# Keys of the two wide blocks: 32x32 turns on VectorE and moves inside SBUF in place of TensorE transposes

## Chip, cores and metric

The kernel runs as one launch on the 8 cores of one Trainium2 chip; no core speaks to another, and each recomputes the recurrence state that precedes its own frames. The metric is the device time of the slowest core in microseconds (us). Everything is float32; a product of two float32 arrays is made of three TensorE matmuls (high by high, high by low, low by high), so each operand is split into a high part (ScalarE) and a low part (VectorE).

## Reference

One layer of an encoder trunk with an HGRN2 recurrence as token mixer and a SwiGLU channel mixer:

```
h = rmsnorm(x) * g_mix
q, f, i, g = split(h @ w_in)
fg = lb + (1 - lb) * sigmoid(f);  k = 1 - fg;  logf = log(fg)
o, state = chunked scan of (q, k, i, logf)      # state' = diag(decay) state + k^T i
x = x + (rmsnorm(o) * silu(g)) @ w_out
x = x + (silu(rmsnorm(x) @ w_gate) * (rmsnorm(x) @ w_up)) @ w_down
```

x has 2048 + 64 frames of 1024 features. The other states of the reference (retention, convolution, attention caches) are passed through.

## The kernel before, in words

**Three stages.** Each core owns 264 frames. *Stage one* goes over the frames before its own, newest first, in groups g = 0 to 4: three single blocks of 256 frames and two wide blocks of 512 (`SINGLES, DOUBLES = 3, 2`). Each group has 8 products, one for each 128 of the 1024 key features; J = 8g + m counts them from 0 to 39, so the wide blocks are J = 24 to 39. *Stage two* ("key sums") multiplies the keys, frames on partitions, with the frames themselves in 7 block products of 7 units each; u counts these 49 units, and a unit is 12 matmuls of 512 columns. *Stage three* handles the core's own frames: projections, chunk scan, output, SwiGLU.

**One product J of stage one.** `forget(g, m)` on TensorE: 24 matmuls into one of five banks (`F_BANK`). `normed` on VectorE (line 1289) scales the bank by the rows of 1/rms into `fn`, of which there are two buffers. `sigmoid` on ScalarE (line 951). `decay` on VectorE: lines 1295, 1302 and 1304, a running product over the frames. `decayed_keys` on GpSimd (lines 1750 to 1753): differences of that product, which are the decayed keys, features on partitions. `turn_keys` on TensorE (line 505): one 128x128 transpose for each 128 frames, two in a single block and four in a wide one. `keep_keys_turned` on ScalarE (line 964): copies each into `kraw`, frames on partitions, scaled by the frame's 1/rms. `turned_after(J)` says up to which product the transposes have gone when J's matmuls are issued; the last three stand in stage two (`LATE_TURNS`).

**Order.** Each engine works through one list, written out by hand. In VectorE's list for J come: normed(J), splits of the frames of the next group, decay(J-1), and for the last products `combine_keys` (line 1350), `keys_low` (line 1313) and `frames_low` (line 1321). In ScalarE's: sigmoid(J), squares of frames (line 905, `SQUARE_IN`), the factors 1/rms by table loads, Ln and Exp (`FACTORS_IN`), a diagonal of them (line 926, `LAY_IN`), `keep_keys_turned`, splits of the next frames, `keys_high` (line 981), `frames_high` (line 999), and the rows of 1/rms (line 932, `ROWS_IN`). TensorE spreads the diagonal to rows (`spread_factors`, line 475) after the products in `SPREAD_AFTER`, and for block 3 that is after J = 22. Unit u of stage two waits for `frames_low(u)` and, in every second unit, for `keys_low`; `frames_high` and `frames_low` run three units ahead (`AHEAD = 3`) in rings of four buffers. SyncE's list holds all loads; `load_frames(u)` (line 1857) brings the frames of unit u.

Of the kernel before, what the change touches and what calls it, by code (L numbers as in the profile page):

```python
# [176 lines left out]
def hybrid_layer(nc, x_pre, x_own, x_tok, w_all, small, state_in, y_t, state_mid, state_end,  # L177
# [24 lines left out]
    region_k_end = top[0]  # L202
    region_m = top[0]
# [5 lines left out]
    k_dec, region_raw_end = place("k_dec", [P, 4, WIDE])  # L209
# [43 lines left out]
    x_wide_hi = then("x_wide_hi", [P, KT, WIDE], F32R, start=region_m + 4 * (2 * KT * TB // 2 - 4 * WIDE), end=region_m + half_m)  # L253
    x_wide_lo = then("x_wide_lo", [P, KT, WIDE], F32R, start=region_m + half_m + 4 * (2 * KT * TB // 2 - 4 * WIDE), end=region_m_end)
# [86 lines left out]
    k_dec_ready, carry_ready = sem("k_dec_ready"), sem("carry_ready")  # L341
    t_done, t_kept, kt_hi_ready, kt_lo_ready = sem("t_done"), sem("t_kept"), sem("kt_hi_ready"), sem("kt_lo_ready")
# [109 lines left out]
    with nc.Block() as block:  # L452

        @block.tensor
        def _(pe):
# [52 lines left out]
            def sums_bank_free(n, d):  # L508
# [6 lines left out]
                elif n == 1:  # L515
                    pe.wait_ge(t_kept, GATES)
# [42 lines left out]
            for u in range(UNITS):  # L559
                key_sums(u)  # L560
                if u in LATE_TURNS:
                    turn_keys(LATE_TURNS[u])
# [290 lines left out]
        def _(act):  # L853
# [99 lines left out]
            def keep_keys_turned(J):  # L953

                g, m = divmod(J, KT)
                half, at = m // 4, m % 4 * P
                act.wait_ge(t_done, J + 1)
                if m == 0:
                    act.wait_ge(factor_ready, blocks_of(g)[-1] + 1)
                if J == GATES - KT:  # L960

                    act.wait_ge(x_lo_ready, GATES)
                for i, t in enumerate(tiles_of(g)):
                    op = act_fn(kraw[:, 1 - half, t, at:at + P], bank[T_BANK[J % 2]][:, i * P:(i + 1) * P], ACT.Copy, scale=rstd_col[:, t:t + 1])
                op.then_inc(t_kept, 1)

            def keys_high(n, p):

                if n == 0:
                    act.wait_ge(t_kept, KT * SINGLES + 4)  # L970
                    act.wait_ge(f_done, GATES - KT + p + 1)
                else:
# [6 lines left out]
                    else:  # L979
                        act.wait_ge(t_kept, GATES)  # L980
# [20 lines left out]
            def keep_sums(n, d):  # L1001
# [37 lines left out]
            for J in range(GATES):  # L1039
# [203 lines left out]
        def _(dve):  # L1243
# [62 lines left out]

            def keys_low(n, p):
# [15 lines left out]
            def combine_frames(u):  # L1323
# [6 lines left out]
                elif n == 1 and t == 4:  # L1330
                    dve.wait_ge(t_done, GATES)
# [655 lines left out]
```

## Time and profile before

| | us |
|---|---|
| median of 3 runs | 703.74 |
| the three runs | 686.71, 703.74, 716.16 |
| the profiled execution | 686.05 |
| its span, slowest core (core 2) | 684.3 |
| spans of the 8 cores | 679.3 to 684.3 |
| TensorE busy | 672.4 |
| VectorE, ScalarE, GpSimd busy | 452.8, 380.7, 111.1 |

The span is from the first to the last instruction of the slowest core; the profiled execution's own time has 1.75 us more around it. "Busy" counts the time in which an instruction of that engine runs; matmuls overlap in the pipeline, so the spacing of their starts, not their length, says what one costs.

### The profile page before, as it was taken

To read this page: it belongs to the slowest core of one execution; us is meant where nothing else is said; L and a number is where in the kernel's file an instruction comes from. 1 tells how busy PE (TensorE), PEld (TensorE's weight loads), DVE (VectorE), ACT (ScalarE), POOL (GpSimd) and SP (SyncE) were. 2 spreads that over 40 slices of the span, in tenths; PEclk is the share of its full clock that TensorE was granted. 3 is DMA by queue.
4 is the path that set the end of the run, shared out by engine and by line. 5 is a ranking of instruction groups with operands and counts; after the bars stand their busy time and mean duration, and the time that the engine had idled before them with its cause. 6 is when DMAs were issued, how large, how long until landed. Compare 5 with 4: busy or idle time off the path is not lost.

```text
span 684.3 us, 11890 instructions; the slowest of 8 cores (679.3 to 684.3 us)
## 1 busy us (share of the span) xinstructions
PE 672.4 (98%) x4716; PEld 627.6 (92%) x4716; DVE 452.8 (66%) x680; ACT 380.7 (56%) x653; POOL 111.1 (16%) x185
## 2 busy tenths in 40 slices
PE   7899989999999999999999999999999999999998
PEld 7899978888888888888999999999999999999998
DVE  3577844485888786779678787529757666665442
ACT  5879774663466555448596532477675444444331
POOL 1034422222440000004000000000312222221000
PEclk9999999999999999999999999999999999999999
DMA  8829555000027333584443225316557555555660
GB/s 222 271 85 225 125 176 163 1 1 0 16 78 207 101 108 95 152 270 157 130 154 124 93 93 186 128 58 231 172 165 229 190 178 178 181 171 169 188 203 32
DMA packets 34951, 97.62 MB, mean 143 GB/s; under 512 B 3808, under 2 KB 8928, under 8 KB 34336
## 3 DMA queue, kind: packets, MB, share of 16 engines
q1 hardware_dynamic: 34320, 94.76, 44.6%
q0 software_dynamic: 576, 2.10, 1.3%
q8 instruction: 37, 0.61, 0.4%
q14 instruction: 18, 0.15, 0.1%
HBM read 94.46 MB, written 3.18 MB: 143 GB/s over the span
## 4 chain that ended last, share of the span: by engine, by line
PE 90%; DVE 3%; ACT 2%; DMA 2%; issue 1%; POOL 1%; SPq 1%; DVEq 0%; ACTq 0%
PE bank L457 26%; PE bank L459 26%; PE bank L458 26%; PE bank L623 4%; DMA xt<-x_tok 2%; PE bank L608 2%; PE bank L505 2%; PE bank L723 1%; PE bank L763 1%; DVE cum L1300 1%; PE bank L746 1%; DVE wf_lo L1247 1%; SPq L1810 1%; PE bank L732 1%; DVE x_pre_lo L1268 1%
## 5 line engine op out<-in xcount | busy, mean ns | idle before, releaser
L870 ACT ACTIVATE w_hi<-w_raw 128x1024 fp32r<-128x1024 f32 (+1 forms) x108 | 112.0, 1042 | 135.2 <-PE bank L459 105.4
L1253 DVE TENSOR_TENSOR w_lo<-w_raw,w_hi 128x1024 fp32r<-128x1024 f32 (+1 forms) x108 | 129.7, 1204 | 77.9 <-ACT w_hi L870 77.5
L457 PE MATMUL bank<-h_hi,w_hi 128*128 128x264 f32 x352 | 100.2, 285 | 0.5 <-DVE h_lo L1674 0.5
L458 PE MATMUL bank<-h_lo,w_hi 128*128 128x264 f32 x352 | 99.8, 283 | 0.0
L459 PE MATMUL bank<-h_hi,w_lo 128*128 128x264 f32 x352 | 99.7, 283 | 0.0
L457 PEld LDWEIGHTS bank<-h_hi,w_hi 128*128 128x128 f32 x352 | 66.3, 188 | 0.7 <-DVE h_lo L1674 0.7
L458 PEld LDWEIGHTS bank<-h_lo,w_hi 128*128 128x128 f32 x352 | 66.3, 188 | 0.0
L459 PEld LDWEIGHTS bank<-h_hi,w_lo 128*128 128x128 f32 x352 | 66.0, 188 | 0.0
L457 PE MATMUL bank<-x_pre_hi,wf_hi 128*128 128x256 f32 x192 | 56.8, 296 | 4.3 <-DVE x_pre_lo L1268 2.3
L457 PE MATMUL bank<-x_hi,w_hi 128*128 128x264 f32 x192 | 55.1, 287 | 0.0
L458 PE MATMUL bank<-x_lo,w_hi 128*128 128x264 f32 x192 | 54.4, 283 | 0.0
L459 PE MATMUL bank<-x_hi,w_lo 128*128 128x264 f32 x192 | 54.4, 283 | 0.0
L458 PE MATMUL bank<-x_pre_lo,wf_hi 128*128 128x256 f32 x192 | 54.3, 283 | 0.0
L459 PE MATMUL bank<-x_pre_hi,wf_lo 128*128 128x256 f32 x192 | 54.3, 283 | 0.0
L457 PE MATMUL bank<-x_wide_hi,wf_hi 128*128 128x512 f32 x128 | 51.4, 401 | 0.0
L951 ACT ACTIVATE fn<-fn 128x256 f32<-128x256 f32 (+1 forms) x40 | 20.1, 503 | 54.8 <-DVE fn L1289 54.8
L1289 DVE TENSOR_TENSOR fn<-bank,rstd_pre 128x256 f32<-128x256 f32 (+1 forms) x40 | 21.2, 530 | 44.4 <-PE bank L459 33.5
L457 PE MATMUL bank<-a_hi,w_hi 128*128 128x264 f32 x176 | 50.1, 285 | 0.0
L459 PE MATMUL bank<-x_wide_hi,wf_lo 128*128 128x512 f32 x128 | 50.1, 391 | 0.0
L459 PE MATMUL bank<-a_hi,w_lo 128*128 128x264 f32 x176 | 50.0, 284 | 0.0
L458 PE MATMUL bank<-x_wide_lo,wf_hi 128*128 128x512 f32 x128 | 49.9, 390 | 0.0
L458 PE MATMUL bank<-a_lo,w_hi 128*128 128x264 f32 x176 | 49.7, 282 | 0.0
(226 smaller groups left out, 1796.0 us busy)
## 6 DMA issues: line engine op xcount, KB each, us to landing
w_raw<-w_all SPq DMA_DIRECT2D x100, 512.0 KB, 4.0
xk_raw<-x_tok SPq DMA_DIRECT2D x63, 256.0 KB, 3.6
xt<-x_tok SPq DMA_DIRECT2D x14, 512.0 KB, 8.7
w_stage<-w_all SPq DMA_DIRECT2D x8, 512.0 KB, 9.5
x_wide_raw<-x_pre SPq DMA_DIRECT2D x8, 512.0 KB, 7.6
w_raw<-w_all SPq DMA_DIRECT2D x8, 384.0 KB, 3.9
x_raw<-x_pre SPq DMA_DIRECT2D x2, 1024.0 KB, 8.0
x_own_raw<-x_own SPq DMA_DIRECT2D x1, 1056.0 KB, 8.5
```

The costliest lines, as they stand in the source:

```text
L457: pe.matmul(out, sta_hi, mov_hi, start=start, stop=False, skip_group_check=loose)
L458: pe.matmul(out, sta_hi, mov_lo, start=False, stop=False, skip_group_check=loose)
L459: return pe.matmul(out, sta_lo, mov_hi, start=False, stop=stop, skip_group_check=loose)
L505: mm = pe.transpose(bank[T_BANK[J % 2]][:, tile(i)], k_dec[:, J % 4, tile(i)], ident[:])
L608: mm = pe.matmul(bank[(J + 1) % OWN_BANKS][:, S_AT:S_AT + P], m_sum[:, dt, tile(m)], w_raw[:, (P_I + m) % RING, tile(dt)], start=False, st ...
L623: mm = pe.matmul(bank[G_BANK[m % 2]][:, 0:TB], lo if part == 2 else hi, x_lo[:, i] if part == 1 else x_hi[:, i], start=i == 0 and part == ...
L723: mm = pe.matmul(bank[U_BANK[c][half]][:, tile(s)], kh_tok[p0:p0 + n, g, tile(h)], v_tok[p0:p0 + n, g, tile(h)], start=True, stop=True)
L732: pe.matmul(unit_sums(u), ones[:], by_unit(osq, u), start=True, stop=True).then_inc(onorm_done, 1)
L870: act_fn(w_hi[:, i % RING, 0:cols], w_raw[:, i % RING, 0:cols], ACT.Copy).then_inc(w_hi_ready, 1)
L951: act_fn(to, to, ACT.Sigmoid).then_inc(sig_ready, 1)
L1253: nc.vector.tensor_tensor(w_lo[:, i % RING, 0:cols], w_raw[:, i % RING, 0:cols], w_hi[:, i % RING, 0:cols].bitcast(F32), ALU.subtract).the ...
L1289: nc.vector.tensor_tensor(fn[:, J % 2, 0:w], bank[F_BANK[J % len(F_BANK)]][:, 0:w], rows, ALU.mult).then_inc(fn_ready, 1)
```

## The change

The keys of the wide blocks no longer go through TensorE. VectorE turns the 128x512 decayed keys in blocks of 32x32 into `key_blocks` (one instruction a product). Products go in pairs, `batch` B = 0 to 7. The blocks then have to go to other partitions: SyncE issues 8 DMAs a batch and ScalarE another 8, each from 32 partitions of `key_blocks` to 32 partitions of `kraw`, 4 runs of 256 bytes a partition; `key_blocks` has two places. When a pair of batches has landed, ScalarE scales four rows of 128x512 in place (`scale_keys`). `kraw` holds its columns in another order, and the copies out of the sums' banks (`keep_sums`, `add_sums`) put them back. All 64 transposes of the wide blocks and their 64 copies go. Several places in the lists move too: squares of frames 6 to 9 and the factors of blocks 3 and 4 stand earlier on ScalarE (`SQUARE_IN`, `FACTORS_IN`, `LAY_IN`), key combinations and the last decays elsewhere on VectorE. `k_dec_wide` lies on the last two buffers of the ring that `frames_low` writes, so `frames_low(2)` stands behind `turn_keys(38)`.

```diff
+TURNED = KT * SINGLES
+BATCHES = 4 * DOUBLES
+
+
+def batch(B):
+
+    g, quarter = divmod(B, 4)
+    return tiles_of(SINGLES + g), quarter // 2, quarter % 2, 2 * B + 2
...
-    return {KT * SINGLES - 1: 19, KT * SINGLES: 21, KT * SINGLES + 1: 22, KT * SINGLES + 2: 23}.get(J, J - 5 if J < KT * SINGLES else J - 3)
+    return {KT * SINGLES - 1: 19, KT * SINGLES: 21, KT * SINGLES + 1: 22}.get(J, J - 5 if J < KT * SINGLES else TURNED - 1)
...
-LATE_TURNS = {0: GATES - 3, 2: GATES - 2, 4: GATES - 1}
-SQUARE_IN = {4: 2, 5: 3, 8: 4, 9: 5, 16: 6, 17: 7, 18: 8, 19: 9, 24: 10, 25: 11, 26: 12, 27: 13}
-FACTORS_IN = {6: (1,), 10: (2,), 20: (3, 4), 28: (5, 6)}
-LAY_IN = {6: 1, 10: 2, 20: 3, 22: 4, 28: 5, 29: 6}
+SCALE_IN = {31: ((0, 0), (0, 1)), 32: ((0, 2), (0, 3)), 35: ((1, 0), (1, 1)), 36: ((1, 2), (1, 3)), 39: ((2, 0), (2, 1))}
+SCALE_IN_UNIT = {0: ((2, 2), (2, 3)), 5: ((3, 0), (3, 1), (3, 2), (3, 3))}
+MOVE_IN = {27: 0, 29: 1, 31: 2, 33: 3, 35: 4, 37: 5, 39: 6}
+SQUARE_IN = {4: 2, 5: 3, 8: 4, 9: 5, 13: 6, 14: 7, 17: 8, 18: 9, 24: 10, 25: 11, 26: 12, 27: 13}
+FACTORS_IN = {6: (1,), 10: (2,), 19: (3, 4), 28: (5, 6)}
+LAY_IN = {6: 1, 10: 2, 19: 3, 22: 4, 28: 5, 29: 6}
...
-FIRST_COMBINED_IN = {GATES - 6: 0, GATES - 5: 1, GATES - 4: 2, GATES - 3: 3}
+FIRST_COMBINED_IN = {26: 0, 27: 1, 33: 2}
...
-HIGH_PAIR_IN, LOW_PAIR_IN = {2: 0, 4: 1, 5: 2, 6: 3}, {4: 0, 5: 1, 6: 2, 7: 3}
+HIGH_PAIR_IN, LOW_PAIR_IN = {2: 0, 4: 1, 5: 2, 6: 3}, {4: 0, 5: 1, 6: 2}
...
     region_k_end = top[0]
+    k_dec, _ = place("k_dec", [P, 4, NB], offset=region_k_end - 4 * 4 * NB)
+    k_dec_wide, _ = place("k_dec_wide", [P, 2, WIDE], offset=region_k_end - 2 * 4 * WIDE)
...
+    key_blocks, region_raw_end = place("key_blocks", [P, 2, 4 * 4, 2, 32])
     xsq, _ = place("xsq", [P, 2, TB])
...
+    k_dec_last = then("k_dec_last", [P, WIDE], start=region_m + 4 * (2 * KT * TB // 2 - 4 * WIDE), end=region_m + half_m)
...
+    def moved_count(B):
+
+        return 16 * 16 * (B // 2 + 1)
+
+    def decayed(J):
+
+        if J < TURNED:
+            return k_dec[:, J % 4]
+        return k_dec_wide[:, J % 2] if J < GATES - 1 else k_dec_last[:]
...
                 key_sums(u)
-                if u in LATE_TURNS:
...
             def keep_keys_turned(J):
 
                 g, m = divmod(J, KT)
-                half, at = m // 4, m % 4 * P
+                half, head = m // 4, m % 4
                 act.wait_ge(t_done, J + 1)
                 if m == 0:
                     act.wait_ge(factor_ready, blocks_of(g)[-1] + 1)
-                if J == GATES - KT:
-
+                for i, t in enumerate(tiles_of(g)):
+                    to = kraw[:, 1 - half, t].rearrange("p (i m a) -> p m i a", i=4, m=4)[:, head]
+                    src = bank[T_BANK[J % 2]][:, i * P:(i + 1) * P].rearrange("p (i a) -> p i a", i=4)
+                    op = act_fn(to, src, ACT.Copy, scale=rstd_col[:, t:t + 1])
+                op.then_inc(t_kept, 1)
+
+            def move_keys(B):
+
+                tiles, half, pair, turned_count = batch(B)
+                act.wait_ge(keys_turned, turned_count)
+                if B == 4:
                     act.wait_ge(x_lo_ready, GATES)
-                for i, t in enumerate(tiles_of(g)):
-                    op = act_fn(kraw[:, 1 - half, t, at:at + P], bank[T_BANK[J % 2]][:, i * P:(i + 1) * P], ACT.Copy, scale=rstd_col[:, t:t + 1])
-                op.then_inc(t_kept, 1)
+                for j in range(2, 4):
+                    for i in range(4):
+                        src = key_blocks[32 * i:32 * i + 32, B % 2, j:4 * len(tiles):4].rearrange("p t m a -> p t (m a)")
+                        to = kraw[32 * j:32 * j + 32, 1 - half, tiles.start:tiles.stop, P * i + 64 * pair:P * i + 64 * pair + 64]
+                        act.dma_start(to, src).then_inc(keys_moved[B % 2], 16)
+
+            def scale_keys(B, i):
+
+                tiles, half, _, _ = batch(2 * B)
+                if i == 0:
+                    act.wait_ge(keys_moved[0], moved_count(2 * B))
+                    act.wait_ge(keys_moved[1], moved_count(2 * B + 1))
+                    act.wait_ge(factor_ready, blocks_of(SINGLES + B // 2)[-1] + 1)
+                to = kraw[:, 1 - half, tiles[i]]
+                op = act_fn(to, to, ACT.Copy, scale=rstd_col[:, tiles[i]:tiles[i] + 1])
+                if i == len(tiles) - 1:
+                    op.then_inc(keys_kept, 1)
 
             def keys_high(n, p):
...
                 for i in x_behind_slot(J):
                     x_wide_high(g + 1 - SINGLES, i)
+                for B, i in SCALE_IN.get(J, ()):
+                    scale_keys(B, i)
+                if J in MOVE_IN:
+                    move_keys(MOVE_IN[J])
...
-                if u in LATE_TURNS:
-                    keep_keys_turned(LATE_TURNS[u])
                 if pair_in_step(u):
                     keys_high(*pair_in_step(u))
+                for B, i in SCALE_IN_UNIT.get(u, ()):
+                    scale_keys(B, i)
+                if u == 3:
+                    move_keys(BATCHES - 1)
                 if OWN_X_AT <= u < OWN_X_AT + KT // 2:
...
 
+            def turn_keys(J):
+
+                B, within = divmod(J - TURNED, 2)
+                dve.wait_ge(k_dec_ready, 2 * J + 2)
+                if within == 0 and B > 1:
+                    dve.wait_ge(keys_moved[B % 2], moved_count(B - 2))
+                nc.vector.transpose(key_blocks[:, B % 2, :, within], decayed(J).rearrange("p (q b) -> p q b", b=32)).then_inc(keys_turned, 1)
...
+                    dve.wait_ge(keys_moved[0], moved_count(BATCHES - 2))
+                    dve.wait_ge(keys_moved[1], moved_count(BATCHES - 1))
                 for r, s, half in raws(u):
...
-                    dve.wait_ge(t_kept, KT * (SINGLES + 1))
+                    dve.wait_ge(t_kept, KT * min(p + 1, SINGLES))
+                    if p == PAIRS - 1:
+                        dve.wait_ge(keys_kept, 2)
                     nc.vector.tensor_tensor(raw_keys(0, 1, p), raw_keys(0, 1, p), raw_keys(0, 0, p), ALU.subtract).then_inc(keys_combined, 1)
...
                         x_wide_low(0, k)
-                if J >= 1:
+                if 1 <= J < GATES - 1:
                     decay(J - 1)
+                if J >= TURNED + 2:
+                    turn_keys(J - 2)
                 for i in x_behind_slot(J):
                     x_wide_low(g + 1 - SINGLES, i)
                 if J in FIRST_COMBINED_IN:
                     combine_keys(0, FIRST_COMBINED_IN[J])
                 if g == GATE_GROUPS - 1 and m in LOW_PAIR_IN:
                     keys_low(0, LOW_PAIR_IN[m])
-                if g == GATE_GROUPS - 1 and m >= KT - AHEAD:
-                    frames_low(m - (KT - AHEAD))
+                if J == GATES - 2:
+                    frames_low(1)
+                    decay(J)
+                elif J == GATES - 3:
+                    frames_low(0)
+            turn_keys(GATES - 2)
+            dve.wait_ge(keys_turned, GATES - 1 - TURNED)
+            frames_low(2)
             decay(GATES - 1)
             for u in range(UNITS):
...
                 frames_low(u + AHEAD)
+                if u == 0:
+                    turn_keys(GATES - 1)
+                    combine_keys(0, 3)
+                if u == 1:
+                    keys_low(0, 3)
...
                 m = J % KT
                 w = gate_width(J)
-                key = k_dec[:, J % 4, 0:w]
+                key = decayed(J)
 
                 pool.wait_ge(scan_ready, J + 1)
-                if J >= 4:
+                if TURNED <= J < TURNED + 2:
+                    pool.wait_ge(t_done, TURNED - 2 if J == TURNED else TURNED)
+                elif J >= TURNED + 2:
+                    pool.wait_ge(keys_turned, J - 1 - TURNED)
+                elif J >= 4:
 
                     pool.wait_ge(t_done, J - 3)
+                if J == GATES - 1:
+                    pool.wait_ge(f_done, GATES)
                 nc.gpsimd.tensor_tensor(key[:, 0:1], carry[:, m:m + 1], cum[:, J % 2, 0:1], ALU.subtract).then_inc(k_dec_ready, 1)
...
                     sp.dma_start(xk_raw[:, r % XR], x_tok[HALF_T * s + unit(u)[1]][:, half * HALF:(half + 1) * HALF]).then_inc(xk_loaded[r % XR], 16)
+
+            def move_keys(B):
+
+                tiles, half, pair, turned_count = batch(B)
+                sp.wait_ge(keys_turned, turned_count)
+                if B == 4:
+                    sp.wait_ge(x_lo_ready, GATES)
+                for j in range(2):
+                    for i in range(4):
+                        src = key_blocks[32 * i:32 * i + 32, B % 2, j:4 * len(tiles):4].rearrange("p t m a -> p t (m a)")
+                        to = kraw[32 * j:32 * j + 32, 1 - half, tiles.start:tiles.stop, P * i + 64 * pair:P * i + 64 * pair + 64]
+                        sp.dma_start(to, src).then_inc(keys_moved[B % 2], 16)
 
...
             sp.wait_ge(wf_lo_ready, KT)
-            for u in range(UNITS):
+            for u in range(XR):
+                load_frames(u)
+            for B in range(BATCHES - 2):
+                move_keys(B)
+            for u in range(XR, UNITS):
+                if u == XR + 3:
+                    move_keys(BATCHES - 1)
+                if u == XR + 1:
+                    move_keys(BATCHES - 2)
```

## Rows read from the trace of the kernel before

**Rows 1.** The page: the span, and busy time by engine

```profile
span 684.3 us, 11890 instructions; the slowest of 8 cores (679.3 to 684.3 us)
...
PE 672.4 (98%) x4716; PEld 627.6 (92%) x4716; DVE 452.8 (66%) x680; ACT 380.7 (56%) x653; POOL 111.1 (16%) x185
```

**Rows 2.** Busy us in a stretch: PE, PEld, DVE, ACT, POOL; clock, DMA share, GB/s

```profile
185.00:191.00 6.00, 6.00 (x30) 4.99 (x29) 5.36 (x7) 2.70 (x7) 3.20 (x4) 1.00 0.17 45
```

**Rows 3.** Timeline of PE, one wide product: start us, length us, instruction

```profile
150.31 0.60 PE L505 MATMUL bank<-ident,k_dec 128*128 128x128 f32 x4
...
152.59 0.39 PE L459 MATMUL bank<-x_wide_hi,wf_lo 128*128 128x512 f32 x1
...
155.99 0.39 PE L459 MATMUL bank<-x_wide_hi,wf_lo 128*128 128x512 f32 x1
156.22 0.60 PE L505 MATMUL bank<-ident,k_dec 128*128 128x128 f32 x4
```

**Rows 4.** Timeline of PE at the spread after J = 22; idle time in brackets

```profile
88.63 0.28 PE L459 MATMUL bank<-x_pre_hi,wf_lo 128*128 128x256 f32 x1
91.01 1.10 PE L475 MATMUL bank<-diag,ones 128*128 128x256 f32 x2 [2.10 <-ACT diag L926]
```

**Rows 5.** Busy us and clock (third column from the right), the stretch behind it

```profile
92.00:94.00 2.00, 2.00 (x11) 2.00 (x10) 1.17 (x2) 1.99 (x7) 0.00 (x1) 0.50 1.00 409
```

**Rows 6.** Chain that ended last: start us, us, what

```profile
92.54 0.21 PE bank L457
...
94.92 0.12 PE bank L457
```

**Rows 7.** The same chain at the next spread

```profile
102.24 0.43 PE bank L475 x2
```

**Rows 8.** Timeline of ACT ahead of that spread

```profile
84.48 1.05 ACT L905 ACTIVATE xt<-xt 128x1024 f32<-128x1024 f32 x1
...
87.06 1.28 ACT L911 ACT_TABLE_LOAD   x1
...
90.26 0.69 ACT L926 ACTIVATE diag<-ident,rstd_col 128x128 f32<-128x128 f32 x2
```

**Rows 9.** Timeline of DVE in the wide blocks

```profile
168.27 0.69 DVE L1289 TENSOR_TENSOR fn<-bank,rstd_pre 128x512 f32<-128x512 f32 x1 [2.08 <-PE bank L459]
168.88 0.54 DVE L1295 TENSOR_SCALAR fn<-fn,oml,lb 128x512 f32<-128x512 f32 x1
...
170.24 0.75 DVE L1304 TENSOR_TENSOR_SCAN cum<-fn,cum,zeros 128x256 f32<-128x256 f32 x1
170.91 1.20 DVE L1350 TENSOR_TENSOR kraw<-kraw 128x1024 f32<-128x1024 f32 x1
...
198.53 1.27 DVE L1321 TENSOR_TENSOR xk_lo<-xk_raw,xk_hi 128x512 fp32r<-128x512 f32 x2
```

**Rows 10.** Timeline of ACT in the wide blocks

```profile
180.84 0.64 ACT L951 ACTIVATE fn<-fn 128x512 f32<-128x512 f32 x1 [3.31 <-DVE fn L1289]
181.38 1.12 ACT L964 ACTIVATE kraw<-bank,rstd_col 128x128 f32<-128x128 f32 x4
182.38 1.08 ACT L981 ACTIVATE kt_hi_even<-kraw 128x1024 fp32r<-128x1024 f32 x1
183.32 0.64 ACT L999 ACTIVATE xk_hi<-xk_raw 128x512 fp32r<-128x512 f32 x1
```

**Rows 11.** Timeline of SyncE's queue: the first and the last of six loads

```profile
111.44 0.43 SPq L1857 DMA_DIRECT2D xk_raw<-x_tok  x1
...
113.83 0.43 SPq L1857 DMA_DIRECT2D xk_raw<-x_tok  x1
```

**Rows 12.** Chain, at the program's start: the sixth DMA that SyncE issues

```profile
3.16 2.10 SPq L1810
```

**Rows 13.** Busy us, clock, DMA share and GB/s while the first DMAs start

```profile
1.00:2.00 1.00, 0.83 (x4) 0.84 (x5) 0.11 (x1) 1.00 (x1) 0.93 (x6) 1.00 0.09 9
2.00:3.00 1.00, 1.00 (x6) 1.00 (x6) 0.00 (x1) 0.30 (x2) 0.45 (x4) 1.00 0.56 41
```

More of the change, by code:

```diff
@@ L208, in hybrid_layer @@
     cum, _ = place("cum", [P, 2, WIDE])
-    k_dec, region_raw_end = place("k_dec", [P, 4, WIDE])
+    key_blocks, region_raw_end = place("key_blocks", [P, 2, 4 * 4, 2, 32])
     xsq, _ = place("xsq", [P, 2, TB])
@@ L341, in hybrid_layer @@
     k_dec_ready, carry_ready = sem("k_dec_ready"), sem("carry_ready")
+    keys_turned, keys_moved, keys_kept = sem("keys_turned"), [sem("keys_moved_even"), sem("keys_moved_odd")], sem("keys_kept")
     t_done, t_kept, kt_hi_ready, kt_lo_ready = sem("t_done"), sem("t_kept"), sem("kt_hi_ready"), sem("kt_lo_ready")
@@ L395, in turned_here, with in_bank_order, bank_sums @@
         return range(max(turned_after(J - 1) + 1, 0), turned_after(J) + 1)
+    def moved_count(B):
[4 more added lines that the diff above has]
+        return k_dec_wide[:, J % 2] if J < GATES - 1 else k_dec_last[:]
+    def in_bank_order(t):
+        return t.rearrange("p (m i a) -> p i m a", i=4, m=4)
+    def bank_sums(n, d):
+        return bank[M_BANK[M_SET[n]][d]][:].rearrange("p (i m a) -> p i m a", i=4, m=4)
     def raw_keys(s, j, p):
@@ L515, in sums_bank_free @@
                 elif n == 1:
-                    pe.wait_ge(t_kept, GATES)
+                    pe.wait_ge(t_kept, TURNED)
                     pe.wait_ge(fn_ready, GATES)
@@ L959, in keep_keys_turned @@
                     act.wait_ge(factor_ready, blocks_of(g)[-1] + 1)
-                if J == GATES - KT:
-                    act.wait_ge(x_lo_ready, GATES)
-                for i, t in enumerate(tiles_of(g)):
-                    op = act_fn(kraw[:, 1 - half, t, at:at + P], bank[T_BANK[J % 2]][:, i * P:(i + 1) * P], ACT.Copy, scale=rstd_col[:, t:t + 1])
-                op.then_inc(t_kept, 1)
+                for i, t in enumerate(tiles_of(g)):
[7 more added lines that the diff above has]
+                if B == 4:
+                    act.wait_ge(x_lo_ready, GATES)
+                for j in range(2, 4):
[13 more added lines that the diff above has]
+                    op.then_inc(keys_kept, 1)
             def keys_high(n, p):
                 if n == 0:
-                    act.wait_ge(t_kept, KT * SINGLES + 4)
+                    act.wait_ge(t_kept, TURNED)
+                    act.wait_ge(keys_kept, 1)
                     act.wait_ge(f_done, GATES - KT + p + 1)
@@ L979, in keys_high @@
                     else:
-                        act.wait_ge(t_kept, GATES)
+                        act.wait_ge(keys_kept, 3 if n == 2 else 4)
                 act_fn(kt_hi[n % 2][:, pair_tiles(p)], raw_keys(*KEYS_OF[n], p), ACT.Copy).then_inc(kt_hi_ready, 1)
@@ L1005, in keep_sums @@
                 if n == 2:
-                    act_fn(to, bank[M_BANK[0][d]][:], ACT.Copy, scale=gmix[:, d:d + 1]).then_inc(m_kept, 1)
+                    act_fn(in_bank_order(to), bank_sums(n, d), ACT.Copy, scale=gmix[:, d:d + 1]).then_inc(m_kept, 1)
                 else:
-                    act_fn(to, bank[M_BANK[M_SET[n]][d]][:], ACT.Copy).then_inc(m_kept, 1)
+                    act_fn(in_bank_order(to), bank_sums(n, d), ACT.Copy).then_inc(m_kept, 1)
             def scale_sums(q, d):
@@ L1352, in combine_keys @@
                     dve.wait_ge(kt_lo_ready, PAIRS + p + 1)
-                    dve.wait_ge(t_kept, GATES)
+                    dve.wait_ge(keys_kept, 2 if p == 0 else 4)
                     nc.vector.tensor_tensor(raw_keys(0, 1, p), raw_keys(1, 1, p), raw_keys(0, 1, p), ALU.subtract).then_inc(keys_combined, 1)
@@ L1379, in add_sums @@
                 dve.wait_ge(m_kept, 16 if n == 4 else 8)
-                nc.vector.tensor_tensor(to, bank[M_BANK[M_SET[n]][d]][:], to, ALU.add).then_inc(m_added, 1)
+                nc.vector.tensor_tensor(in_bank_order(to), bank_sums(n, d), in_bank_order(to), ALU.add).then_inc(m_added, 1)
             nc.vector.memset(eps[:], EPS)
```

2 lines of the change are left out of this document (removed).

## Prediction

> **What bounds the kernel now.** The page's busy times come first: TensorE is busy for 672.4 of 684.3 us, so time can only leave the span through TensorE's list, or enter it where TensorE is made to wait [rows 1]. The table by stretches shows the same inside the wide blocks: 6.00 of 6.00 us on TensorE at full clock, with VectorE at 5.36 and ScalarE at 2.70 [rows 2]. Third, TensorE's timeline at one wide product, for what a transpose costs it. Fourth, the one long wait of TensorE near the moved steps, at the spread behind J = 22: the matmul stream stops at 88.63 us and goes on at 91.01 us, put down to the diagonal on ScalarE [rows 4]. Behind it the granted clock is 0.50 of full speed, the lower level of 1.2 GHz [rows 5].
>
> **What goes.** A wide product with its four transposes takes 156.22 - 150.31 = 5.91 us. Its matmuls start every (155.99 - 152.59) / 15 = 0.227 us, so 24 of them take 5.44 us [rows 3]. The difference, 0.47 us, is the price of four transposes on the path; 16 products give 7.5 us, three of them in stage two.
>
> The wait behind J = 22: with a spacing of 0.12 us [rows 6] the next matmul could start at 88.75, so 2.26 us are idle [rows 4]. At half clock the spread's two matmuls take 1.10 us [rows 4] against 0.43 at the next spread [rows 7], and ten matmuls from 92.54 on take 0.21 against 0.12 [rows 6]: 0.67 + 0.94 = 1.6 us. Together 3.9 us. The change puts Ln one product earlier, and no square stands in that place any more: the table load can begin at 84.48 instead of 87.06, and the diagonal's last part is ready at 90.96 - 2.58 = 88.4 us [rows 8], 0.35 us before TensorE asks. What is late next is the split of the last four frame tiles of the first wide block, which ScalarE now reaches with little to spare; I take off 0.4. This gain is 3.5 us, between 0 (the squares moved to J = 13 and 14 find their frames not yet loaded) and 3.9.
>
> ScalarE's 64 copies go as well, 1.00 us a product from start to next start [rows 10]. TensorE did not wait for them in the wide blocks, so they are worth nothing by themselves; they make room for the new work.
>
> **What comes, hidden.** Sixteen turns of 128x512 on VectorE. No row shows one: a 128x512 scalar operation follows its like after 0.57 us at the low end, two scans of 256 columns make 1.5 us at the high end [rows 9]. I take 0.6, since the turn has one input and no running value. TensorE may run five products ahead by its banks, so the turns alone stop nothing. GpSimd now waits for the turn of J - 2, which stands one product earlier in VectorE's list. The sums' copies in another column order move the same number of elements. On SyncE the loads of unit 6 and later now stand behind six batches, whose last is released at J = 37; unit 6 is split in ScalarE's step 3, some 15 us later.
>
> The 128 moves themselves: a batch is 2,048 runs, 512 KB. By bytes, 45 GB/s at a share of 0.17 [rows 2] scale to 265 GB/s: 2.0 us. By packets: while the constants (128 runs of 136 bytes, 17 KB) and the first 33 KB of weights arrived, the 16 engines were busy for 0.09 + 0.56 us of two stretches at 9 and 41 GB/s [rows 13], 10.4 us of engine time for 136 packets, 0.076 us each; 2,048 of these on 16 engines take 9.7 us. A batch comes every 10.9 us and is asked for two products later at the earliest, so either end stays covered. The Trainium skill (DMA: Bandwidth & Descriptors, Specifications) gives 512 bytes as the least transfer for full rate, which speaks for the slow end; its section Why small descriptors are slow (HBM only) exempts transfers inside SBUF, which speaks for the fast one. By the first the time goes towards the 696 us of rival 2, by the second the sum stays; no row here shows a transfer inside SBUF.
>
> **What comes, on the path.** ScalarE has to issue 8 DMAs a batch, in its own list, between steps that others need. The trace has no DMA issued by ScalarE. The nearest row is SyncE: the first and the sixth of six loads are 2.39 us apart, 0.48 each [rows 11]; 8 make m = 3.8 us. Below, m can be near 0 if ScalarE hands DMAs over without being held; above, one issue with five in flight took 2.10 us [rows 12], so five at 0.48 and three at 2.10 make 8.7.
>
> Where it decides is the way into stage two. Count from f(37), the end of J = 37's matmuls. VectorE: normed 0.61, decay 2.03, turn(35) 0.6 [rows 9]. ScalarE waits for that turn, issues batch 5 (m), then does keys_high 0.94 and frames_high(0) 0.64 [rows 10]; frames_low(0) 0.6 [rows 9] is then at f(37) + 5.5 + m. Behind it on VectorE stand normed(38), decay(37), turn(36), keys_low, frames_low(1), decay(38): 0.61 + 2.03 + 0.6 + 1.2 + 0.6 + 2.03 = 7.1. Then normed(39) 0.7, on ScalarE sigmoid(39) 0.54, two rows scaled 1.2, batch 6 (m), frames_high(2) 0.64, and on VectorE frames_low(2) 0.7: 3.8 + m. So frames_low(2) is done at f(37) + 16.4 + 2m. TensorE, without transposes, wants it for unit 2 at f(37) + 2 x 5.44 + 2 x 2.72 = f(37) + 16.3. It waits 2m + 0.1 = 7.7 us (0.7 of that at unit 1). Before, keys and frames were split with no DMA in between, and no such wait is there.
>
> A turn at 1.5 us would add 1.8 (two on this chain). Batch 6's turn of J = 38 waits for GpSimd, but that ends before. After a wait of this size I expect what rows 4 to 6 show: half clock for 91.01 to 94.7, 3.7 us in which half is lost, 1.8 us. The next wait, unit 4 for turn(39) and GpSimd's keys before it, some 1 us, is then covered by the slow matmuls.
>
> **Sum**, against the profiled execution's 686.05: - 7.5 - 3.5 + 7.7 + 1.8 = - 1.5, so 684.5 us. With m from 2.6 to 5 and the ends above its own range is 681 to 689. The profiled execution lies 0.1% below the lowest of the three runs and 2.5% below their median, 703.74; the runs spread over 29 us. My figure stands on the level of the profiled execution and the lowest run.
>
> **Rivals.** 1, *ScalarE is not held*: m near 0 and the chain ends at 16.4 against 16.3. What is left is unit 4's wait, 1 us: 686.05 - 11.0 + 0.1 + 1 = 676. For it: issuing is not counted as work of an engine, and no row shows ScalarE doing it. Against it: SyncE is held 0.43 us by each.
> 2, *the queue is full* (slower than before): ScalarE's issues go no faster than the moves drain, m = 9.7. Place: the same chain, 2m = 19.4: 686.05 - 11.0 + 19.5 + 1.8 = 696; ScalarE's list would then be the longest from J = 31 on, a few us more. It ends slower than before from 2m = 9.2, that is 0.58 us an issue. For it: rows 12 and the packet price. Against: the six loads of rows 11 went out unhindered. The Trainium skill (DMA: Bandwidth & Descriptors, Issuing engines are not separate DMA queues) says that SP's and ACT's transfers share the same 16 engines, so that a second issuer saves only issue time; no row here has two issuers at once.
> 3, *the earlier factors do not come*: the wait behind J = 22 stays: 688. For it: only 0.35 us in hand. Against: ScalarE's steps ahead of it have room.
>
> **How the numbers follow.** Forecast 0.52, rival 1 0.22, rival 2 0.14, rival 3 0.12. The range, 674 to 703, takes in rival 1 with its turn and gate errors, rival 2 with ScalarE's list behind it, and so a part of the distance that lies between a run and the median of runs here. 2%, 13.7 us, is about what a measurement of this kernel can tell from no change. Faster by more needs under 672.3: 0.04, the far end of rival 1. Slower by more needs over 699.8: 0.10, most of it rival 2. Within: 0.86.
>
> **What would show it.** Right: TensorE's wide products spaced 5.44 us; no wait at the spread behind J = 22 and full clock behind it; one wait of TensorE of some 7 us at unit 2, put down to frames_low, with 8 issues of about 0.48 us on ScalarE ahead of it, twice. Wrong: no such wait (rival 1); ScalarE's issues far above 0.5 us each and waits also inside the wide blocks (rival 2); turns far over 0.6 us, or frames 8 and 9 landing after J = 17 (rival 3).

## The result, and the profile after

| | kernel before | changed kernel |
|---|---|---|
| median, beside it on the same chip | 695.23 (685.21 to 716.16) | 695.11 (693.79 to 697.03) |
| ratio to the kernel before | | 1.0145, 95% from 1.0123 to 1.0168 |
| profiled execution, its slowest core's span | 686.05, 684.3 | 697.03, 695.3 |
| granted clock, mean of a core | 0.997 to 1.000 | 0.985 to 0.990 |

The ratio compares undisturbed executions alone (685.21 and 686.71 us of the kernel before), which is why the two medians do not show it. The changed kernel is slower by 1.45%, some 9.9 us; run once more on another occasion it gave 1.0149 (1.0114 to 1.0183). The forecast was 1.5 us faster.

The page of the changed kernel: span, busy time by engine, and engines' shares in the chain that ended last.

```profile
span 695.3 us, 11855 instructions; the slowest of 8 cores (689.1 to 695.3 us)
PE 669.9 (96%) x4652; PEld 624.3 (90%) x4652; DVE 463.7 (67%) x696; ACT 373.6 (54%) x605; POOL 109.1 (16%) x185
PE 79%; DVE 7%; ACTq 5%; ACT 3%; DMA 2%; issue 2%; SPq 1%; POOL 1%; DVEq 0%
```

TensorE has 64 instructions fewer and is busy for 2.5 us less, but the span is 11.0 us longer than in [rows 1]. So time went into waits. ACTq, ScalarE while it issues DMAs, holds 5% of the chain.

**What came as forecast.** VectorE's timeline: two wide products, each started by TensorE's bank, and a turn with what follows it.

```profile
122.41 0.69 DVE L1351 TENSOR_TENSOR fn<-bank,rstd_pre 128x512 f32<-128x512 f32 x1 [0.38 <-PE bank L493]
127.84 0.69 DVE L1351 TENSOR_TENSOR fn<-bank,rstd_pre 128x512 f32<-128x512 f32 x1 [2.12 <-PE bank L493]
...
177.74 0.69 DVE L1375 STREAM_TRANSPOSE key_blocks<-k_dec_wide 128x512 f32<-128x512 f32 x1
178.35 1.81 DVE L1383 TENSOR_TENSOR kt_lo_even<-kraw,kt_hi_even 128x1024 fp32r<-128x1024 f32 x1
```

The products are 5.43 us apart instead of 5.91 [rows 3], and a turn of 128x512 holds VectorE for 0.61 us.

TensorE at the spread behind J = 22, and the clock behind it (third column from the right):

```profile
89.22 0.28 PE L493 MATMUL bank<-x_pre_hi,wf_lo 128*128 128x256 f32 x1
89.34 0.59 PE L509 MATMUL bank<-diag,ones 128*128 128x256 f32 x2
```

```profile
92.00:94.00 2.00, 2.00 (x17) 1.87 (x16) 1.86 (x4) 1.02 (x4) 0.94 (x3) 1.00 0.88 132
```

No wait and full clock, against [rows 4] and [rows 5]. Of the other cores, core 1 still waited 1.1 us there, with full clock behind it.

**What was not in the forecast.** ScalarE in J = 27 to 29, TensorE at the spread behind J = 29, and the stretches around it (PE, PEld, DVE, ACT, POOL, clock, DMA share, GB/s):

```profile
120.32 7.19 ACTq L1008 DMA_DIRECT2D kraw<-key_blocks  x8
127.55 0.63 ACT L983 ACTIVATE fn<-fn 128x512 f32<-128x512 f32 x1 [8.19 <-issue]
128.20 1.28 ACT L943 ACT_TABLE_LOAD   x1
...
131.40 0.69 ACT L958 ACTIVATE diag<-ident,rstd_col 128x128 f32<-128x128 f32 x2
```

```profile
127.42 0.39 PE L493 MATMUL bank<-x_wide_hi,wf_lo 128*128 128x512 f32 x1
132.15 1.22 PE L509 MATMUL bank<-diag,ones 128*128 128x256 f32 x2 [4.34 <-ACT diag L958]
```

```profile
126.00:132.00 6.00, 1.81 (x8) 1.15 (x7) 3.25 (x5) 4.30 (x7) 1.81 (x5) 0.92 0.23 48
132.00:138.00 6.00, 5.85 (x14) 4.62 (x15) 0.00 (x0) 2.59 (x5) 0.00 (x0) 0.51 0.34 71
```

Batch 0's eight issues stand in ScalarE's J = 27. Sigmoid(28), Ln, Exp and the diagonal of block 5 queue behind them, and TensorE stands for 4.34 us, then runs at 0.51 of full clock. On the other cores the wait is 2.45 to 4.17 us.

Batch 0 took 7.19 us to issue, longer than the batches below. The source line of ScalarE's moves gives the shortest, median and longest issue in ns; the second line is from the queues' table of 121 to 126 us:

```profile
L1008 ACTq DMA_DIRECT2D kraw<-key_blocks x64: 592/626/2266, 120.3 to 217.9; - x64
```

```profile
q8 instruction: 1, 0.02, 2.7%
```

The longest, 2.27 us, is batch 0's fifth. SyncE's fourth, beside it, took 2.61 us, and both ended at 125.3 us, 0.4 us behind a 16 KB packet of the instruction queue. Seven cores have such a pair in batch 0; core 4 has none, and it has the shortest wait, 2.45 us. So by estimate some 1.9 us of core 0's wait (4.34 - 2.45) came with that one issue; that the packet held it is not shown, since no run changed it.

**The way into stage two.** TensorE's waits there, then the chain that ended last through them (start, us, what):

```profile
192.05 0.50 PE L491 MATMUL bank<-kt_hi_even,xk_hi 128*128 128x512 f32 x1 [1.60 <-DVE xk_lo L1391]
197.62 0.50 PE L491 MATMUL bank<-kt_hi_even,xk_hi 128*128 128x512 f32 x1 [2.55 <-DVE xk_lo L1391]
207.79 0.79 PE L491 MATMUL bank<-kt_hi_even,xk_hi 128*128 128x512 f32 x1 [7.15 <-DVE xk_lo L1391]
```

```profile
183.50 0.61 DVE key_blocks L1375
184.13 0.60 ACTq L1008
184.76 0.88 ACTq L1008
...
186.32 0.63 ACTq L1008
186.97 0.63 ACTq L1008
187.63 0.63 ACTq L1008
188.29 0.62 ACTq L1008
188.94 0.63 ACTq L1008
...
189.69 1.06 ACT kt_hi_even L1037
190.75 0.53 ACT xk_hi L1055
191.30 0.04 DVE xk_lo L1391
...
200.75 1.32 ACT kraw L1018 x2
...
205.64 0.63 ACTq L1008
...
206.32 0.64 ACT xk_hi L1055
207.05 0.70 DVE xk_lo L1391
```

```profile
204.00:210.00 6.00, 2.21 (x5) 1.82 (x6) 2.88 (x5) 3.68 (x6) 0.15 (x1) 0.50 0.55 141
```

It is the forecast's chain, link by link: turn, eight issues, keys_high, frames_high, frames_low, and once more with batch 6. But one issue follows the next after 0.655 us (the second of a batch takes 0.88), a batch holds ScalarE for 5.45 us, and the waits sum to 11.3 us (8.7 to 10.2 on the other cores).

**Balance on the slowest core.** Turned products 16 x 0.48 = 7.7 less; the wait and half clock behind J = 22, 3.9 less; the waits into stage two 11.3 more; half clock behind them (12 matmul spacings take 207.79 to 213.04 = 5.25 us, where 2.72 are normal) 2.5 more; the wait behind J = 29 4.3 more; half clock behind that 2.8 more. Sum: 9.3 more, of 11.0 measured. Of the remaining 1.7 us, 0.6 is there before any of this: the last matmul ahead of the spread behind J = 22 starts at 89.22 us, and at 88.63 in [rows 4]. The other 1.1 us I cannot assign.

The moves' transfers, over 118 to 200 us; the queue's line gives packets, MB and the share of 16 engines, the other KB each and median us to landing:

```profile
q10 hardware_dynamic: 6912, 1.58, 9.3%
...
kraw<-key_blocks ACTq DMA_DIRECT2D x48, 32.0 KB, 1.9
```

A packet costs 0.093 x 16 x 82 / 6912 = 0.018 us of one engine. A move makes 6912 / 48 = 144 packets, 16 more than its runs, so a batch of 16 moves drains in some 2.5 us (an estimate), where the forecast bounded it by 2.0 and 9.7. The Trainium skill (DMA: Bandwidth & Descriptors, Why small descriptors are slow (HBM only)) exempts transfers inside SBUF from the penalty on small runs; the trace goes with it: 2.5 us lies near the bound by bytes, and a packet costs 0.018 us against the 0.076 of [rows 13].

### The profile page after: what moved, and what is told of

The parts are those of the page before. It is cut to its first block, busy times and chain, and to the rows that moved or that the text cites. A ratio compares the mean times of both kernels' runs of the same rounds, so it can differ in the third digit from the quotient of the medians.

```text
span 695.3 us, 11855 instructions; the slowest of 8 cores (689.1 to 695.3 us)
## 1 busy us (share of the span) xinstructions
PE 669.9 (96%) x4652; PEld 624.3 (90%) x4652; DVE 463.7 (67%) x696; ACT 373.6 (54%) x605; POOL 109.1 (16%) x185
## 4 chain that ended last, share of the span: by engine, by line
PE 79%; DVE 7%; ACTq 5%; ACT 3%; DMA 2%; issue 2%; SPq 1%; POOL 1%; DVEq 0%
PE bank L491 23%; PE bank L492 23%; PE bank L493 23%; ACTq L1008 5%; PE bank L655 4%; DMA xt<-x_tok 2%; PE bank L640 2%; DVE cum L1364 1%; DVE fn L1357 1%; PE bank L755 1%; DVE x_wide_lo L1337 1%; PE bank L795 1%; DVE key_blocks L1375 1%; DVE cum L1362 1%; PE bank L778 1%
## 5 line engine op out<-in xcount | busy, mean ns | idle before, releaser
L491 PE MATMUL bank<-kt_hi_even,xk_hi 128*128 128x512 f32 x112 | 45.2, 403 | 11.3 <-DVE xk_lo L1391 11.3
```

The lines of the kernel that those rows point to most:

```text
L491: pe.matmul(out, sta_hi, mov_hi, start=start, stop=False, skip_group_check=loose)
```

## The experiments

All ratios are to the kernel before, run on the same chip in the same session, where it took some 685.5 us. The theory: the time is lost because ScalarE is held while it issues, in two places of its list.

**1. SyncE issues ScalarE's half too, batches 0 to 5.**

```diff
-MOVE_IN = {27: 0, 29: 1, 31: 2, 33: 3, 35: 4, 37: 5, 39: 6}
+MOVE_IN = {39: 6}
...
-                for j in range(2):
+                for j in range(4 if B < BATCHES - 2 else 2):
                     for i in range(4):
```

> SyncE issues all 16 moves of batches 0 to 5 and ScalarE none of them; ScalarE keeps its halves of batches 6 and 7. Theory (what costs is that ScalarE issues, some 5.45 us a batch, in two places of its list): the wait at the spread behind J = 29 (4.3 us, with half clock behind it, some 3 us) goes, and the wait on the way into stage two falls by one batch's issue, from 11.3 to about 6 us; together some 12 to 13 us below the changed kernel, so about 682 us and 0.995 of the kernel before. Rival one (the moves themselves, or a queue that carries them, are what is late): SyncE's 16 issues take at least 10 us a batch, the moves land later than now, and the time is that of the changed kernel or longer, 695 to 705. Rival two (VectorE's turns are what is late): unchanged, 694 to 697.

Measured: 1.0012 (1.0000 to 1.0023). SyncE's queue, VectorE's turn of J = 38, and TensorE's wait, on core 0:

```profile
117.90 69.40 SPq L1961 DMA_DIRECT2D kraw<-key_blocks  x96
```

```profile
188.70 0.71 DVE L1375 STREAM_TRANSPOSE key_blocks<-k_dec_wide 128x512 f32<-128x512 f32 x1 [4.15 <-DMA kraw<-key_blocks]
```

```profile
PE bank L491 <- DVE xk_lo L1391: 9.2, 1, 9.2
```

The wait behind J = 29 is gone (0.2 us on one core), as the theory has it. The one into stage two stayed, 8.7 to 10.1 us on cores 0 to 5, for another reason: SyncE's 96 issues fill 69.4 us, 0.60 us each in the median, so that the sixth batch lands late, and VectorE and ScalarE wait for it. Sixteen issues a batch are too many for SyncE too. And SyncE needs 0.60 us with ScalarE silent, and 0.604 beside it in the changed kernel. ScalarE is slowed a little: its second issue takes 0.88 us where both engines start a batch together, and 0.62 in batch 1 on core 0, which SyncE had begun 2.3 us earlier.

**2. Ln, Exp and the diagonal of block 5 ahead of batch 0.**

```diff
-FACTORS_IN = {6: (1,), 10: (2,), 19: (3, 4), 28: (5, 6)}
-LAY_IN = {6: 1, 10: 2, 19: 3, 22: 4, 28: 5, 29: 6}
+FACTORS_IN = {6: (1,), 10: (2,), 19: (3, 4), 27: (5, 6)}
+LAY_IN = {6: 1, 10: 2, 19: 3, 22: 4, 27: 5, 29: 6}
```

> Ln and Exp of blocks 5 and 6 and the diagonal of block 5 stand in J = 27, ahead of the first batch's moves, in place of J = 28 behind them; nothing else differs. Theory: TensorE's wait of 4.3 us at the spread behind J = 29 goes, and with it the half clock behind it (about 3 us): 687.5 to 690, 1.003 to 1.006 of the kernel before; the wait into stage two stays at 11 us. Rival (the wait there is made up for later anyhow, since TensorE waits into stage two on a chain that VectorE and ScalarE set, not TensorE): the stage-two wait grows by what is taken away here, and the time stays at 695.

Measured: 1.0113 (1.0080 to 1.0145). TensorE's waits, first on core 0 and then on core 2 (total, times, longest):

```profile
PE bank L491 <- DVE xk_lo L1391: 10.4, 2, 6.9
...
PE bank L491 <- DVE x_wide_lo L1337: 1.7, 1, 1.7
```

```profile
PE bank L491 <- DVE xk_lo L1391: 11.6, 3, 7.1
PE bank L509 <- ACT diag L958: 3.8, 2, 3.4
```

The wait behind J = 29 is gone everywhere, but of the 7.1 us that it and its clock cost in the balance only some 2 came back, and the two ratios' intervals overlap: five cores now wait 1.1 to 1.8 us near 140 us for the splits of the second wide block, which stand behind batch 1 on ScalarE, and the waits into stage two remain. On cores 2 and 3, moreover, the spread at 90 us waited 3.4 us in this execution, and the slowest core sets the time. The theory had the place right and its worth too high; how much too high this run can't say well.

**3. The earlier squares and factors alone, in the kernel before.**

```diff
-SQUARE_IN = {4: 2, 5: 3, 8: 4, 9: 5, 16: 6, 17: 7, 18: 8, 19: 9, 24: 10, 25: 11, 26: 12, 27: 13}
-FACTORS_IN = {6: (1,), 10: (2,), 20: (3, 4), 28: (5, 6)}
-LAY_IN = {6: 1, 10: 2, 20: 3, 22: 4, 28: 5, 29: 6}
+SQUARE_IN = {4: 2, 5: 3, 8: 4, 9: 5, 13: 6, 14: 7, 17: 8, 18: 9, 24: 10, 25: 11, 26: 12, 27: 13}
+FACTORS_IN = {6: (1,), 10: (2,), 19: (3, 4), 28: (5, 6)}
+LAY_IN = {6: 1, 10: 2, 19: 3, 22: 4, 28: 5, 29: 6}
```

> The kernel before with only the earlier squares and factors (frames 6 to 9 squared in J = 13, 14, 17, 18; Ln, Exp and diagonal of block 3 in J = 19). By the prediction's second term the wait of 2.26 us behind J = 22 and the half clock behind it go: 3.5 to 3.9 us less, 0.994 to 0.995 of the kernel before. Rival (the factors were not what the spread waited for, or the clock would have been at half there anyway): 1.000, within 1 us.

Measured: 0.9964 (0.9950 to 0.9977), 2.5 us less (1.6 to 3.4). The wait of 2.1 us is gone, but for 0.4 and 0.6 us on two cores. The forecast's second term is there, somewhat smaller.

**4. GpSimd issues ScalarE's half.** In GpSimd's list, with semaphores of its own:

```diff
                 decayed_keys(J)
+                if J >= TURNED + 2 and J % 2 == 0:
+                    move_keys((J - TURNED) // 2 - 1)
...
+            move_keys(BATCHES - 1)
             add_squares(0)
```

> GpSimd issues the half of the moves that ScalarE issues now, behind its own keys of J = 26, 28, ...; ScalarE issues none. Theory (ScalarE held by its issues): both waits of TensorE go but for what GpSimd makes late; if GpSimd needs no more than 5.4 us for 8, 695 - 4.3 - 3 - 11 - 3 = 674 to 678 us, 0.985 to 0.99 of the kernel before. If GpSimd is held longer by an issue than ScalarE, its keys of the next product come late, VectorE waits for them at its turns, and the wait into stage two stays in part: 680 to 690. Rival (the transfers of the moves are what is late): 695 or more.

Measured: 0.9924 (0.9894 to 0.9954), some 680 us. GpSimd's issues on core 5, and TensorE's waits on core 0:

```profile
L1861 POOL DMA_DIRECT2D kraw<-key_blocks x64: 548/548/688, 122.6 to 199.3; - x64
```

```profile
PE bank L492 <- DVE xk_lo L1393: 2.0, 2, 1.5
```

The same moves, the same bytes and the same turns, and the kernel is 2.2% faster than the changed one: the transfers and VectorE's turns were not the cause. Unit 2 waits 1.55 us on every core; the forecast's chain with m = 0 leaves 0.1. The slowest core, 5, had a wait of 1.95 us at the spread behind J = 22 (ScalarE waited 3.39 us there for a frame to square) and one of 2.9 us near 213 us, so the time lies above the expectation.

**5. Half of it: ScalarE issues four, GpSimd four.** As in 4, with the rows of a move shared out (j = 3 goes to GpSimd):

```diff
-                for j in range(2, 4):
+                for j in range(2, 3):
                     for i in range(4):
```

> ScalarE issues four of its eight moves a batch and GpSimd the other four; SyncE its eight as before. Theory (the time is lost in proportion to how long ScalarE is held, m, 5.45 us a batch with eight): m is 2.7, the wait at the spread behind J = 29 falls from 2.5 to 4.3 us to under 1.6 or nothing, and that into stage two from 11 (8.7 to 11.3 over the cores) to 2m = 5.5 us or less, with what is lost at half clock: 682 to 688, about midway between the kernel with eight on ScalarE (1.0145 of the kernel before) and that with none (0.992), that is 1.000 to 1.005. Rival (it is not the length but that ScalarE waits in its list for VectorE's turn at all): near the kernel with eight, 1.01 or more.

Measured: 0.9968 (0.9947 to 0.9989). TensorE's waits on core 0:

```profile
PE bank L496 <- DVE xk_lo L1399: 5.2, 2, 4.5
```

ScalarE is held for 2.82 us a batch; no wait behind J = 29 on any core, 0.5 to 0.7 us at unit 1 and 4.4 to 4.6 at unit 2. The time came out below the expectation.

**6. ScalarE's moves cut in two: 16 issues with half the runs each.**

```diff
+                        for r in range(2):
+                            src = key_blocks[32 * i:32 * i + 32, B % 2, j + 8 * r:8 * r + 8:4].rearrange("p t m a -> p t (m a)")
```

> Each move that ScalarE issues is cut in two with half the runs (64 of 256 bytes in place of 128): 16 DMAs a batch on ScalarE for the same bytes. It asks what the length of an issue hangs on. If on the DMA itself: each still takes 0.68 us, ScalarE is held 10.9 us a batch, which is all the time that two products take, and the time rises by at least 11 us into stage two and 5 us at the spread behind J = 29, more as ScalarE's list becomes the bound: 715 us or more, 1.04 or more of the kernel before. If on the runs: about 0.34 us each, 5.45 us a batch, and the time stays at 695, 1.013 to 1.017.

Measured: 1.0686 (1.0653 to 1.0719), 732.95 us. ScalarE at batch 5, and TensorE's waits, core 0:

```profile
204.76 10.59 ACTq L1009 DMA_DIRECT2D kraw<-key_blocks  x16
```

```profile
PE bank L491 <- DVE xk_lo L1392: 40.5, 5, 25.4
PE bank L509 <- ACT diag L958: 8.6, 1, 8.6
```

10.59 / 16 = 0.66 us an issue, as with twice the runs. The price is one of the DMA instruction. With experiments 4 and 5 and the changed kernel this makes a series:

| ScalarE held a batch, us | wait behind J = 29 | waits of units 0 to 2 | ratio |
|---|---|---|---|
| 0 | none | 1.6 | 0.9924 |
| 2.8 | none | 4.9 to 5.2 | 0.9968 |
| 5.45 | 2.5 to 4.3 | 8.7 to 11.3 | 1.0145 |
| 10.6 | 8.5 to 9.6 | 34.6 to 38.3 | 1.0686 |

The hold is that of the later batches on core 0; batch 0 of the changed kernel took 5.3 to 7.2 us. From 2.8 to 5.45 the waits into stage two grow by about twice the added hold, as a chain with two batches on it must; below that by little more than once, and above by some five times, where a batch's hold is nearly the 10.9 us in which two products pass.

**7. keys_high and frames_high ahead of the moves in J = 37 and 39.**

```diff
-                if J in MOVE_IN:
-                    move_keys(MOVE_IN[J])
                 if g == GATE_GROUPS - 1 and m in HIGH_PAIR_IN:
                     keys_high(0, HIGH_PAIR_IN[m])
                 if g == GATE_GROUPS - 1 and m >= KT - AHEAD:
                     frames_high(m - (KT - AHEAD))
+                if J in MOVE_IN:
+                    move_keys(MOVE_IN[J])
```

> In J = 37 and 39 ScalarE does keys_high and frames_high first and the moves of batches 5 and 6 behind them; nothing else differs. Theory (the way into stage two is a chain through ScalarE that holds two batches' issues): one of the two leaves the chain, the waits into stage two fall by about 5 us, from 11 to about 6, and the time by 5 to 6 us: 688 to 690, 1.005 to 1.008 of the kernel before; the wait at the spread behind J = 29 stays at 2.5 to 4.3 us. Rival (ScalarE's list is the longest from J = 31 on whatever the order in the last three products): the waits stay at 11 us and the time at 695.

Measured: four executions from 685.45 to 697.39 us, too far apart for a ratio, so it was run again.

> The kernel with keys_high and frames_high ahead of the moves in J = 37 and 39, once more, since its four runs lay between 685.5 and 697.4 us. Theory: 2 to 3 us of wait into stage two in place of 11, and 3 to 4 at the spread behind J = 29 as before: 685 to 688, 1.000 to 1.005. Rival (order makes no difference): 695.

Measured: 1.0001 (0.9981 to 1.0021). TensorE's waits on core 0:

```profile
PE bank L509 <- ACT diag L958: 4.4, 2, 4.0
PE bank L491 <- DVE xk_lo L1391: 3.1, 2, 2.8
```

Four lines in another order, as many issues as before, and some 10 us are back, about twice what the first expectation gave: both batches left the chain, and the waits into stage two are 2.4 to 4.1 us over the cores. The wait behind J = 29 stayed, 2.3 to 4.4 us. So into stage two it is the place of the issues, ahead of what TensorE waits for, and not their sum. Beside it the changed kernel ran once more.

> The changed kernel once more, on the same chip as its variants: 693 to 697, 1.012 to 1.017 of the kernel before, with 2.5 to 4.3 us of wait at the spread behind J = 29 and 9 to 11 us into stage two on every core. If the waits were a matter of one chip or one execution, they would differ by more than this.

Measured: 1.0149, with 3.1 to 3.6 us behind J = 29 and 8.8 to 11.3 into stage two.

**8. Both reorderings: the edits of 2 and 7 together.**

> ScalarE issues all its moves, but Ln, Exp and the diagonal of block 5 stand ahead of batch 0's, and keys_high and frames_high of J = 37 and 39 ahead of those of batches 5 and 6. Theory (two places in ScalarE's list, each with its own wait): neither the wait at the spread behind J = 29 (2.4 to 4.3 us) nor most of that into stage two (11 us) is left; some 3 us of the latter and 1 to 2 us for the splits of the second wide block's frames remain: 681 to 685, 0.995 to 1.000 of the kernel before. Rival (what is taken away at J = 29 is waited for again into stage two): 686 or more.

Measured: 0.9986 (0.9970 to 1.0002). Against 7 alone that is 1.0 us, within the two intervals, and again far less than the wait behind J = 29 that went; on every core 1.2 to 2.6 us near 140 us came in its place.

**9. GpSimd issues, and ScalarE's scaling later.** As in 4, but first with the whole last batch on GpSimd:

```diff
-SCALE_IN_UNIT = {0: ((2, 2), (2, 3)), 5: ((3, 0), (3, 1), (3, 2), (3, 3))}
+SCALE_IN_UNIT = {0: ((2, 0), (2, 1)), 1: ((2, 2), (2, 3)), 5: ((3, 0), (3, 1), (3, 2), (3, 3))}
...
-                for j in range(2, 4):
+                for j in range(2 if B < BATCHES - 1 else 0, 4):
```

> GpSimd issues ScalarE's half of all batches, and SyncE's half of the last batch too; ScalarE scales the rows of the third pair of batches in units 0 and 1, behind frames_high, in place of J = 39. Theory: against the kernel in which GpSimd issues ScalarE's half, the wait of 1.55 us of unit 2 falls to 0.5, and the wait of 2.6 to 2.9 us near 213 us on two cores (frames that were loaded behind SyncE's half of the last batch) goes: 676 to 679, 0.985 to 0.991 of the kernel before. Rival (the frames are late because of the other loads, and unit 2 waits for VectorE's turn of J = 38): no change from 0.992.

Measured: 0.9955 (0.9936 to 0.9974). Unit 2's wait fell to 0.5 us, but all cores waited 2.3 to 2.8 us near 210 us. ScalarE there:

```profile
205.24 2.56 ACT L1025 ACTIVATE kraw<-kraw,rstd_col 128x512 f32<-128x512 f32 x4 [4.89 <-DMA kraw<-key_blocks]
```

It waits to scale the last pair, whose sixteen moves GpSimd issued in turn, with frames_high queued behind it. So SyncE kept its half of the last batch, one load later than before, and the scaling went one unit later:

```diff
-SCALE_IN_UNIT = {0: ((2, 0), (2, 1)), 1: ((2, 2), (2, 3)), 5: ((3, 0), (3, 1), (3, 2), (3, 3))}
+SCALE_IN_UNIT = {0: ((2, 0), (2, 1)), 1: ((2, 2), (2, 3)), 6: ((3, 0), (3, 1), (3, 2), (3, 3))}
...
-                if u == XR + 3:
+                if u == XR + 4:
```

> GpSimd issues ScalarE's half of all batches, SyncE keeps its half (that of the last batch one load later); ScalarE scales the third pair of batches in units 0 and 1 and the last pair in unit 6 in place of unit 5. Theory: the wait of 1.55 us at unit 2 goes, as it did where the last batch was GpSimd's alone, and the wait of 2.3 to 2.8 us near 210 us that came there, for ScalarE's scaling of the last pair, does not come: 0.987 to 0.991 of the kernel before, 676 to 679. Rival (the frames loaded behind SyncE's half are late on some cores whatever ScalarE does): 0.992 to 0.995.

Measured: 0.9904 (0.9884 to 0.9924), 678.96 us median: faster than both kernels. Its interval overlaps that of experiment 4, so what the later scaling adds is not shown. Near 212 us four cores still wait 1.4 to 2.3 us.

## Why the prediction was wrong

**Right.** What bounds the kernel; 0.47 us a product for the transposes; the turn at 0.6 us; the wait behind J = 22 (experiment 3 gives 2.5 us for 3.5); the cover of the transfers; and the chain into stage two with TensorE's wait at unit 2 put down to frames_low. Filled with the measured m, its formula 2m + 0.1 gives 11.0 us, and the cores waited 8.7 to 11.3; for m = 0 and 2.8 it gives 0.1 and 5.7, measured 1.6 and 4.9 to 5.2. The forecast's "some 7 us at unit 2" met 7.15 on the slowest core by luck: units 0 and 1, forecast at 0 and 0.7, waited 1.6 and 2.55 as well.

**Wrong, first: the price of an issue.** The forecast took 0.48 us from SyncE's loads of frames [rows 11] as the nearest row; a move costs 0.655 to 0.68 on ScalarE, so m is 5.45 and not 3.8, and 2m is 3.3 us more. The text itself set the point from which the change loses at 0.58 us an issue. Rival 2 named the place, the sign and its marks, issues far above 0.5 us and waits inside the wide blocks, but its cause is not what the runs show: a batch drains in some 2.5 us while its issues take 5.45, and an issue with half the runs took as long (experiment 6). Only single issues, as in batch 0, stood for longer. What in the form of a move makes it dearer than a load of frames, the 32 partitions or the source in SBUF, was not tried.

The Trainium skill (DMA: Bandwidth & Descriptors, Issuing engines are not separate DMA queues) calls the time to initiate a DMA "usually small relative to the DMA itself", and says that other issuers save no more than that. Here it is 0.63 us against 1.9 to landing, paid eight times in a row, and handing it to GpSimd is worth 2.2%.

**Wrong, second: a place that was not followed.** The forecast followed ScalarE's issues into J = 37 and 39 and costed the other five batches at nothing. Batch 0's stand ahead of Ln of J = 28: 4.3 us of wait and 2.8 of half clock. Taking that wait away gave only 1 to 2 us while ScalarE kept the other batches (experiments 8 and 2, within their intervals), since others come in its place.

**Wrong, third: the clock behind a wait**, taken at 1.8 us for one place; it was 2.5 and 2.8 in two.

With m at its measured 5.45 alone, the forecast's sum would have been -1.5 + 3.3 = 1.8 us slower; with the missed place's 7.1 and the clock's 0.7 it is 9.6, beside 9.9 measured. That it comes so close is partly luck: the balance, made of measured terms, leaves 1.1 us open.

## What to carry to other kernels

A DMA is an instruction in its issuer's list. Price it by a row of the same form, multiply by the count, and look at every place at which the batch stands for what is queued behind it and who waits for that. An engine that is idle and feeds nobody soon, here GpSimd, is the one to issue; and if there is none, the issues go behind what the bottleneck waits for, which here was worth 10 us without one instruction less.

## What the runs showed of the hardware

- Issuing one move takes 0.60 us on SyncE, 0.63 on ScalarE (0.655 from start to start) and 0.55 on GpSimd; on SyncE it is the same whether ScalarE issues beside it or not, and on ScalarE the same with 64 or 128 runs of 256 bytes. ScalarE's second issue of a batch that both begin together takes 0.88 us.
- In the profiles of the runs that move keys, 235 issues of a move on ScalarE or SyncE took over 1 us. Of these 221 overlapped a 16 KB packet of the instruction queue and ended, in the median, 0.4 us behind it.
- A stop of TensorE of 2.55 us at 197.62 us was followed by matmuls 0.23 us apart, full clock; one of 2.26 us in the kernel before was followed by half clock [rows 4, 5], as were those of 4.3 and 7.2 us. The length of the stop alone does not tell which.
- GpSimd and VectorE slow each other. GpSimd's keys of J = 36 and VectorE's keys_low beside them, in the changed kernel:

```profile
183.72 1.04 POOL L1843 TENSOR_TENSOR k_dec_wide<-cum 128x511 f32<-128x511 f32 x1
```

```profile
184.02 1.82 DVE L1383 TENSOR_TENSOR kt_lo_even<-kraw,kt_hi_even 128x1024 fp32r<-128x1024 f32 x1
```

  With GpSimd already at work VectorE's subtraction takes 1.82 us, where one of the same size took 1.20 in the kernel before [rows 9], and keys_low itself 1.22; the forecast's chain has 1.2 for it. There keys_low, at 177.95 us, had begun first, and GpSimd's 128x511 beside it took 2.03 us. The Trainium skill (GPSIMD Engine Reference, 1. Specifications) says that GpSimd's SBUF interfaces are shared with VectorE, with contention for VectorE instructions that have two SBUF inputs; these rows agree.
